# Weight-difference loads placed three slabs earlier in the SyncE queue of a two-layer encoder

**Profile.** How to read it: one execution, slowest core, us unless ns; L and a number is a source line. 1 busy time by engine, 2 the same in 40 slices (tenths; PEclk the granted TensorE clock), 3 DMA queues, 4 the chain that set the end, 5 groups by cost and what they waited for, 6 DMA issues and landing times.

```text
span 1773.6 us, 29685 instructions
## 1 busy us (share of the span) xinstructions
PE 1703.3 (96%) x12781; PEld 1396.0 (79%) x12781; DVE 1043.3 (59%) x1308; ACT 814.6 (46%) x1233; POOL 447.9 (25%) x403
## 2 busy tenths in 40 slices
PE   7998899999999999999998999999999999999999
PEld 6877787778887787888877887668888888788877
DVE  5477666445343566675676445874534356675666
ACT  5243555535553333443445235874554243453343
POOL 2001322120010373235410111450010066114620
PEclk9999999989999999999999999999999999999999
DMA  7210000133321575366543222003421375356633
GB/s 251 84 48 1 4 4 28 51 141 121 115 100 48 168 243 199 126 209 207 184 147 101 95 96 71 1 1 119 143 78 65 95 251 201 130 196 232 210 103 132
DMA packets 116926, 212.70 MB, mean 120 GB/s; under 512 B 4248, under 2 KB 50939, under 8 KB 116795
## 3 DMA queue, kind: packets, MB, share of 16 engines
q1 hardware_dynamic: 103239, 159.59, 26.9%
q0 software_dynamic: 13264, 51.09, 8.1%
q10 hardware_dynamic: 291, 0.12, 0.0%
HBM read 185.62 MB, written 25.17 MB: 119 GB/s over the span
## 4 chain that ended last, share of the span: by engine, by line
PE 70%; DVE 11%; ACT 8%; POOL 5%; DMA 3%; issue 3%; DVEq 0%; POOLq 0%; ACTq 0%
PE PS L440 45%; PE PS L544 10%; POOL DW L644 3%; DMA diff_dn<-DW 2%; DVE WLO L406 2%; ACT WHI L395 2%; PE PS L1882 1%; DVE SS L2185 1%; PE PS L1194 1%; PE PS L920 1%; PE PS L2016 1%; PE PS L1345 1%; PE PS L1307 1%; PE PS L1851 1%; PE PS L2036 1%
## 5 line engine op out<-in xcount | busy, mean ns | idle before, releaser
L406 DVE TENSOR_TENSOR WLO<-WRAW,WHI 128x2048 fp32r<-128x2048 f32 (+1 forms) x106 | 249.3, 2362 | 304.9 <-ACT WHI L395 304.9
L440 PE MATMUL PS<-HIS,WHI 128*128 128x512 f32 x856 | 335.0, 391 | 3.9 <-DVE LOS L2360 1.5
L440 PE MATMUL PS<-HIS,WLO 128*128 128x512 f32 x856 | 333.2, 389 | 0.0
L440 PE MATMUL PS<-LOS,WHI 128*128 128x512 f32 x856 | 333.1, 389 | 0.0
L395 ACT ACTIVATE WHI<-WRAW 128x2048 fp32r<-128x2048 f32 (+1 forms) x107 | 203.1, 1907 | 233.1 <-PE PS L440 173.1
L440 PE MATMUL PS<-WHI,HIS 128*128 128x512 f32 x608 | 241.3, 397 | 0.1
L440 PE MATMUL PS<-WLO,HIS 128*128 128x512 f32 x608 | 237.9, 391 | 0.0
L440 PE MATMUL PS<-WHI,LOS 128*128 128x512 f32 x608 | 237.7, 391 | 0.0
L440 PEld LDWEIGHTS PS<-HIS,WHI 128*128 128x128 f32 x856 | 160.6, 188 | 41.3 <-issue 2.8
L440 PEld LDWEIGHTS PS<-HIS,WLO 128*128 128x128 f32 x856 | 160.7, 188 | 33.5
L440 PEld LDWEIGHTS PS<-LOS,WHI 128*128 128x128 f32 x856 | 160.7, 188 | 33.1 <-issue 0.2
(11 more groups left out here) (325 smaller groups left out, 2850.4 us busy)
## 6 DMA issues: line engine op xcount, KB each, us to landing
WRAW<-ffn_w_up SPq DMA_DIRECT2D x88, 512.0 KB, 5.0
RW<-ffn_w_down POOLq DMA_DIRECT2D x22, 1024.0 KB, 7.4
diff_dn<-DW POOLq DMA_DIRECT2D x22, 1024.0 KB, 5.3
WRAW<-cross_wkv SPq DMA_DIRECT2D x16, 1024.0 KB, 5.1
PW<-diff_dn SPq DMA_DIRECT2D x8, 1536.0 KB, 8.7
WRAW<-diff_w_in SPq DMA_DIRECT2D x12, 1024.0 KB, 5.2
WRAW<-ab_w_in SPq DMA_DIRECT2D x10, 1024.0 KB, 5.7
PW<-diff_dn SPq DMA_DIRECT2D x8, 1280.0 KB, 7.6
```

Source lines behind the costliest of these rows:

```text
L406: V.e.tensor_tensor(part(WLO[place(i)], i), part(WRAW[raw_slot[i]], i), part(WHI[place(i)], i).bitcast(F32), ALU.subtract).then_inc(S("w_l ...
L440: mm = e.matmul(o, l, r, start=(si == 0 and kk == 0 and q == 0), stop=(si == len(steps) - 1 and kk == nk - 1 and q == 2))
```

**Timings so far.**

| | us |
|---|---|
| median of 3 executions | 1775.31 (1774.54 to 1775.44) |
| the profiled execution, its own time | 1775.44 |
| its span in the profile | 1773.6 |
| TensorE busy | 1703.3 |
| VectorE busy | 1043.3 |
| ScalarE busy | 814.6 |
| GpSimd busy | 447.9 |

**Task.**

```python
def conv_gated_ffn(h, w_up, conv_w, conv_b, w_down):    # w_up 1024 x 5632, w_down 2816 x 1024
    u = h @ w_up
    u_pad = jnp.pad(u, ((0, 0), (pad, pad), (0, 0)))
    u = conv_b + sum(u_pad[:, j:j + seq] * conv_w[j] for j in range(CONV_WIDTH))
    gate, val = jnp.split(u, 2, axis=-1)
    return (jax.nn.silu(gate) * val) @ w_down
```

**Change tried.** The key of `first_weights` was the last slab of each up-projection. It is now the first slab of group 4 in half 0 and of group 3 in half 1: slab 8 of 12, and slab 6 of 10. The loop that uses the dictionary is not changed. No instruction is added or taken away.

```diff
@@ -2738,7 +2738,7 @@
             load_vectors(e, False)
 
             last = {raw_slot[0]: 0, raw_slot[0] ^ 1: None}
-            first_weights = {seven[f"dn{l}{h}"][3] - 1: f"dn{l}{h}" for l in range(2) for h in range(2)}
+            first_weights = {gemms[f"up{l}{h}"][4 - h][0][0][0]: f"dn{l}{h}" for l in range(2) for h in range(2)}
             for i in range(1, len(plan)):
```

**Effect.** Run time went up by 4.7%.

The changed kernel takes 1857.0 us (median of 4 executions, 1855.97 to 1860.23), the kernel before 1774.97 us. The ratio is 1.0466, with a 95% interval from 1.0447 to 1.0483: 82 us slower, where 1855 us had been predicted. The profiled execution took 1855.69 us.

What follows compares the result with a forecast made beforehand. TensorE, busy 1703.3 of 1773.6 us, was taken as the bound. Four late-slab shifts of 74.1 us plus 5.2 us left behind gave 79.3, on 1775.44 about 1855 us; range 1834 to 1868, at 80%.

Steps and rivals of the forecast that it cites:

- When the wait ends: SP's wait for POOL's last store ends at 683.6 or 1501.3 in half 0, 859.4 in half 1 with 1.7 us relief.
- When the slab lands: Slab 9 or 7, queued behind two PW loads, lands 13.8 us (half 0) or 12.8 us (half 1) after the wait.
- Who waits: ACT and DVE stop at the late slab before emptying banks; PE starts 6.0 us after landing; four shifts sum to 74.1 us.
- What the pause leaves behind: After each PE pause, bank pacing and lower clock cost 0.6 us per half 0, 2.0 per half 1, 5.2 in all.
- The down-projection at 0: Earlier weight arrival at the down-projection was costed at 0, with bounds 0 to -6.8 us.
- Overtaking: Rival: in SP's queue the slab is served beside the PW loads, saving 27.6 us: 1827 us; chance 7%.
- a stop only at need: Rival: bank emptying goes on ahead and PE waits only when it needs the late slab: 1798 us; chance 5%.
- a full cover: Rival: the late slabs in the up-projections are all covered, so no change: 1775 us; chance 3%.
- a gain: Rival: PE's 6.8 us of pauses before the down-projection go, with the slabs covered: 1769 us; chance 3%.
- the case worse than forecast: Transfers behind SP's wait go slower or a second slab is late, 5 us each: up to 1875 us; chance 2%.
- The second rival: PE does slab 8 or 6 first, waiting 1.8 us (half 0) or 9.4 (half 1), 22 us in all; chance 5%.
- Its own terms: Upward range: half 1 relief absent, 6 us; clock cost 11 instead of 5.2; landings off by 1 us each, 4.

Runs made afterwards that it cites:

- e1: Changed kernel with SP's early wait for the stores kept, but both PW loads put back behind the last slab: 1823.6 us.
- e7: Changed kernel with only product 0's load behind the early wait, product 1's load put back behind the last slab: 1841.3 us.
- the order experiments: Four kernels emptying banks before the split, in several groups or one, with old and new load places: 1794.9, 1816.1, 1786.4 and 1808.9 us.
- e6: Changed kernel with banks emptied before the split in every up-projection group but the last: 1816.1 us.
- e9: Changed kernel with banks emptied before the split only in the group whose banks stand behind the late slab: 1808.9 us.
- e2: Changed kernel with wait and PW loads one slab later, behind slab 9 of 12 (half 0) and slab 7 of 10 (half 1): 1787.7 us.
- e3: Kernel before with the change made in half 0 of both layers alone: 1806.5 us.
- e4: Kernel before with the change made in half 1 of both layers alone: 1823.7 us.
- e5: Kernel before, weight loads in old places, with banks emptied before the split in every up-projection group but the last: 1794.9 us.
- e8: Kernel before, weight loads in old places, with banks emptied before the split only in group 3 (half 0) or 2 (half 1): 1786.4 us.

**Why the prediction was right.**

The mechanism held. One term of the sum was mis-sized, one small loss had no term, and the rest was off by up to 0.8 us each. By its own steps:

- *When the wait ends.* Half 0 was put at 683.6 by the clock of before. Counted from the start of up00, the last store was issued 0.6 us later than before and landed 6.3 us after its issue instead of 6.1. That is 0.8 us, of which the next two steps give back 0.3 and 0.1: the shift of slab 8 in up00 is 16.3 instead of 15.8. In up10 it was 14.0 (14.3). In half 1 the store was forecast to land 3.2 us earlier by POOL's relief and by a free queue. POOL's rows in the changed kernel, to be held against the earlier trace rows:

```profile
860.91 3.97 POOL L644 TENSOR_TENSOR DW<-RW 128x512 f32<-128x512 f32 x2 [0.56 <-DMA diff_dn<-DW]
...
867.77 0.77 POOL L646 DMA_DIRECT2D diff_dn<-DW  x1 [0.30 <-POOL DW L644]
```

  and the landing of that last store, by its tile:

```profile
DMA to landing us min/median/max: 4.6/4.6/4.6
```

  The two differences take 3.97 us instead of 6.04, 2.1 less, where 1.7 was taken, and the landing is the 4.6 that was taken. DVE makes one split beside them, from 860.01 to 862.49. Counted from the start of up01, the store lands 3.9 us earlier (2.9 in up11). The Trainium skill (SBUF — State Buffer, Who interferes with whom) has VectorE's tensor_tensor with two SBUF inputs shut out GpSimd's reads, and the trace agrees: one split fewer, 2.1 us less for POOL.

- *When the slab lands.* Forecast 13.8 and 12.8 us after the wait, measured 13.5 (up00) and 12.8 (up01). That the slab does not overtake the PW loads is shown by e1 and e7, and by the 3.4 to 3.6 us that each load ahead adds. By the Trainium skill (DMA: Bandwidth & Descriptors, Queues, rings and completion order) a DMA engine takes the descriptors of one ring in order, and these landings agree.

- *Who waits.* 6.0 us from landing to PE were forecast, 5.9 measured. In half 1 the shift of slab 6 is 21.2 and 21.6 us (22.0). The four shifts, each counted from the start of its stage, are 73.1 us, forecast 74.1. That they go through the banks is shown by the order experiments.

- *What the pause leaves behind.* Forecast 0.6 and 2.0 us, in all 5.2. Measured, as the stage's loss less the shift: 1.1, 1.2, 2.6 and 2.5, in all 7.4. The term was mis-sized because the lower clock lasts longer than the 4 us taken: 5.1 us behind the pause, with the granted clock at 0.50 throughout. The first bank's twelve matmuls take 5.2 us (700.14 to 705.34) instead of the 4.7 worked out, 0.5 us in each half. The windows of the changed kernel (columns as in the earlier trace rows):

```profile
700.10:705.20 5.10, 5.06 (x12) 4.02 (x13) 2.27 (x4) 2.52 (x4) 0.00 (x0) 0.50 0.57 191
705.20:710.00 4.80, 4.80 (x22) 3.97 (x22) 3.76 (x6) 1.09 (x2) 0.00 (x0) 1.00 0.00 0
```

- *The down-projection at 0.* Its products lost or won nothing in half 0 (58.41 us in both). In half 1 the stages lost 2.0 and 1.6 us, which the sum had no term for; the last section has what the traces show of it. In the profile this and the 2.2 us above are mostly offset by the 3.7 us of the unchanged start, so that 1855.69 us lies so near to 1855 is partly luck. The median is 2 us above the forecast.

- *The rivals.* Overtaking (1827 us), a stop only at need (1798), a full cover (1775) and a gain (1769) are all excluded by the result. No second slab stopped PE either, as the case worse than forecast had it: of 75.9 us of idle 72.1 are the four pauses, and 3.9 were there before. The second rival was nearly built with e6 and e9. 22 us had been worked out, and 21 and 22 were measured against their bases, but the parts differ. Against its base, e9 loses 0.9 us in up00 and gains 0.2 in up10, instead of losing 1.8 in each. It loses 10.2 and 9.8 us in up01 and up11 instead of 9.4 each, and 3.2 more by the clock in the down-projection. So the sum agrees partly by luck.

- *The range.* Its own terms (6, 5.8 and 4 us above 1855) add up to 1871 at the upper end, and not to 1867. At 1857 us nothing hung on this.

**What to carry to other kernels.**

In a queue with waits in program order, the place of a wait is priced by the first transfer behind it: when the wait ends, plus all that is now issued ahead, against the moment at which the engine comes to use it, and the length of the wait does not enter (e2: 103 us of waiting, 13 us of loss). Then follow that engine's written order: a split that waits for data also holds back the emptying of PSUM behind it, and so stops TensorE a slab earlier than the data is needed. A load that nobody waits for gains nothing by being early (the 6.8 us before the down-projection stayed 6.8), so it belongs behind all that somebody waits for.

**What was not expected of the hardware.**

The granted clock fell at a place that the change does not touch. In half 1 PE stands idle for 2.4 us between products 0 and 1 of the down-projection, before the change and after it. In the kernel before the clock stays at 1.00 behind it. In the changed kernel it is at the lower level (0.50, 1.2 GHz) for 3.4 us soon after. So it is in e3, whose half 1 is the unchanged program. First the kernel before, then e3 (windows, columns as in the earlier trace rows):

```profile
909.00:913.50 4.50, 4.46 (x20) 3.74 (x21) 4.50 (x4) 1.79 (x3) 0.48 (x1) 1.00 1.03 360
```

```profile
928.30:931.70 3.40, 3.40 (x10) 2.61 (x9) 3.40 (x3) 1.27 (x1) 0.02 (x1) 0.50 0.96 331
```

PE has 20 matmuls in the 4.5 us of the first window and 10 in the 3.4 us of the second. The stage from dn01 on takes 62.90 us in e3, 62.98 in the changed kernel, and 61.02 before; in e2 it shows no such fall and takes 61.41. The 0.4 us that e2 has too lie in the norm behind dn01, so the fall itself is worth 1.6 us. In both layers it is there in the changed kernel, e1, e3, e4, e6, e7 and e9, and not in the kernel before, e2, e5 and e8. So the same short pause may or may not cost 1.6 us, as the work around it is shifted in time. What decides it was not isolated here.
